# Mixer norms from column statistics: one-column sums and reciprocals, spread back by TensorE, with the first output split into passes

## What was changed

The sums of squares swap their operands: the squares are the weight and one column of ones is moved, so a sum over 128 tokens lies in one column with a token on each partition; five tiles (the last two overlap) make 128x5. Root and reciprocal are taken of these 128x5 columns. TensorE then spreads a column over all partitions with a matmul of the broadcast column and the identity, and the result is read from PSUM (layernorm of b) or copied by ScalarE (a and silu). The first output unit is split: its passes that need only the high part of the moving operand are issued before and between the square sums, those with the low part after them. VectorE adds the last convolution of a in place of GpSimd, and adds a's squares earlier; the low parts of a's chunks are made two before and two after the centring. The copy of the caches is moved on VectorE and ScalarE.

```diff
+        def column_sums(to):
+            return ps_misc[:, 2 * to + 1, HALF:HALF + TILES + 1]
+        def spread_psum(to):
+            return ps_misc[:, 2 * to:2 * to + 2, :].rearrange("p b n -> p (b n)")[:, 0:T]
...
# GpSimd, last chunk of a
                 if part == 2:
+                    if c == WC - 1:
+                        step(times(b, b, rstd[:]))
+                        pool.wait_ge(taps_added, 1)
+                        times(h, h, b).then_inc(ya_made, 1)
+                        continue
...
# TensorE
-                    if q in (2, 3):
-                        pe.wait_ge(std_made, 5 - q)
-                    elif q > 3:
+                    if q == 2:
+                        pe.wait_ge(scaled_b, WC)
+                    elif q == 3:
+                        pe.wait_ge(spread_took, 1)
+                    else:
...
+            def first_out(o, w, mov, k, first=False, last=False):
+                at = (WC * o + k) * P
+                for a in range(2):
+                    ins = nc.tensor.matmul(out_psum(o)[:, a, :], w[:, 0, at:at + P], half(mov[:, k], a),
+                                           start=first, stop=last)
+                return ins
+            def column_sum(squares, to):
+                for t, at in enumerate(TILE_AT + (T - P,)):
+                    for n, src in enumerate(squares):
+                        ins = nc.tensor.matmul(column_sums(to)[:, t:t + 1], src[:, at:at + P], ones[:, 0:1],
+                                               start=(n == 0), stop=(n == len(squares) - 1))
+                ins.then_inc(sum_done, 1)
+            def spread_columns(n, to):
+                pe.wait_ge(col_rstd_made, n + 1)
+                for t, at in enumerate(TILE_AT + (T_PROMPT,)):
+                    size = min(P, T - at)
+                    ins = nc.tensor.matmul(spread_psum(to)[:, at:at + size], rstd_col[:, n, t:t + 1].broadcast_to([P, P]),
+                                           ident[:, P - size:P], start=True, stop=True)
+                ins.then_inc(spread, 1)
...
             channel_sum(lambda c: proj[:, 2 * c], range(WC), WC, 0)
-            channel_sum(lambda c: sq[:, c], range(WC), WC, 1, SQ_X + WC - 1)
+            pe.wait_ge(act_took, N_IN)
+            pe.wait_ge(hi_made, FIRST_OUT + 1)
+            pe.wait_ge(lo_made, FIRST_OUT + 1)
+            for k in range(WC - 1):
+                pe.wait_ge(mov_hi_made, KC + k + 1)
+                for o in range(2):
+                    first_out(o, w_hi, mov_hi, k, first=(k == 0))
+                    first_out(o, w_lo, mov_hi, k)
+            pe.wait_ge(sq_made, SQ_X + 2 * WC - 1)
+            column_sum([sq[:, c] for c in range(WC)], SPREAD_B)
             pe.wait_ge(a_added, 1)
+            pe.wait_ge(mov_hi_made, KC + WC)
+            for o in range(2):
+                first_out(o, w_hi, mov_hi, WC - 1)
+                first_out(o, w_lo, mov_hi, WC - 1)
             pe.wait_ge(sq_made, SQ_X + 2 * WC)
-            channel_sum(lambda n: sq[:, (WC, KC - 1)[n]], range(2), 2, 0)
-            pe.wait_ge(act_took, N_IN)
-            out_unit(0, 0)
+            column_sum([sq[:, WC], sq[:, KC - 1]], SPREAD_A)
+            pe.wait_ge(ident_made, 2)
+            spread_columns(0, SPREAD_B)
+            for k in range(WC):
+                pe.wait_ge(mov_lo_made, KC + k + 1)
+                ins = first_out(0, w_hi, mov_lo, k, last=(k == WC - 1))
+            ins.then_inc(out_half_done, 1)
+            spread_columns(1, SPREAD_A)
+            for k in range(WC):
+                ins = first_out(1, w_hi, mov_lo, k, last=(k == WC - 1))
+            ins.then_inc(unit_done, 1)
             out_unit(0, 1)
             out_unit(0, 2)
             pe.wait_ge(dve_took, WC)
             pe.wait_ge(silu_added, 1)
-            channel_sum(lambda c: sq[:, c], (0,), 1, 1)
+            column_sum([sq[:, 0]], SPREAD_SILU)
             out_unit(0, 3)
+            spread_columns(2, SPREAD_SILU)
...
# ScalarE
-            root(3, 1, 1.0 / WIDTH)
+            def column_root(n, to):
+                act.wait_ge(sum_done, 3 + n)
+                nc.scalar.activation(std_col[:, n], column_sums(to), ACT.Sqrt, bias=eps[:],
+                                     scale=1.0 / WIDTH).then_inc(col_std_made, 1)
+            def take_spread(n, to, out):
+                act.wait_ge(spread, n + 1)
+                nc.scalar.activation(out, spread_psum(to), ACT.Copy).then_inc(spread_took, 1)
+            column_root(0, SPREAD_B)
+            column_root(1, SPREAD_A)
             split_high(first_out, 2)
+            take_spread(1, SPREAD_A, rstd_a)
             split_high(first_out, 3)
-            act.wait_ge(rstd_made, 2)
-            root(4, 0, 1.0 / WIDTH)
...
# VectorE
-            for c in range(WC - 1):
-                mov_low(KC + c, c, proj[:, 2 * WC + 3 * c], par_col("out_a_g", c))
-            dve.wait_ge(sum_done, 2)
...
             for c in range(1, WC - 1):
                 dve.wait_ge(sq_made, SQ_X + c + 1)
                 ins = nc.vector.tensor_tensor(sq[:, WC], sq[:, WC], sq[:, WC + c], ALU.add)
...
+            dve.wait_ge(taps_made, WC)
+            taps, h = [tap_product(WC - 1, k) for k in range(TAPS_A)], proj[:, 2 * WC + 3 * (WC - 1)]
+            step(nc.vector.tensor_tensor(taps[0], taps[0], taps[1], ALU.add))
...
+                                    ALU.add).then_inc(taps_added, 1)
+            for c in range(2):
+                mov_low(KC + c, c, proj[:, 2 * WC + 3 * c], par_col("out_a_g", c))
+            dve.wait_ge(sum_done, 2)
+            for c in range(WC):
+                nc.vector.scalar_tensor_tensor(out=halves(proj[:, 2 * c]), in0=sum_psum(0), scalar=-1.0 / WIDTH,
+                                               in1=halves(proj[:, 2 * c]), op0=ALU.mult, op1=ALU.add).then_inc(centred, 1)
+            for c in range(2, WC):
+                mov_low(KC + c, c, proj[:, 2 * WC + 3 * c], par_col("out_a_g", c))
+            def column_reciprocal(n):
+                dve.wait_ge(col_std_made, n + 1)
+                nc.vector.reciprocal(rstd_col[:, n], std_col[:, n]).then_inc(col_rstd_made, 1)
+            column_reciprocal(0)
+            column_reciprocal(1)
+            dve.wait_ge(spread, 1)
+            dve.wait_ge(centred, WC)
+            for c in range(WC):
+                nc.vector.tensor_tensor(proj[:, 2 * c], proj[:, 2 * c], spread_psum(SPREAD_B), ALU.mult).then_inc(scaled_b, 1)
...
-            reciprocal(2, rstd[:])
-            dve.wait_ge(rstd_made, 2)
-            dve.wait_ge(centred, WC)
-            for c in range(WC):
-                nc.vector.tensor_tensor(proj[:, 2 * c], proj[:, 2 * c], rstd[:], ALU.mult).then_inc(scaled_b, 1)
-            reciprocal(3, rstd_a)
-            dve.wait_ge(rstd_made, 3)
+            dve.wait_ge(spread_took, 1)
             for q in range(KC - 2):
                 add_output(q, rstd_a)
             for c in range(WC):
                 mov_low(KC + WC + c, WC + c, proj[:, 2 * c + 1], par_col("out_b_g", c))
+            column_reciprocal(2)
             for q in range(KC - 2, KC):
                 add_output(q, rstd_a)
-            reciprocal(4, rstd_b)
-            dve.wait_ge(rstd_made, 4)
+            dve.wait_ge(spread_took, 2)
```

More of the change, by code:

```diff
@@ L186, in build @@
         cache_out = sb("cache_out", [P, N_CACHE])
+        std_col = sb("std_col", [P, 3, TILES + 1])
+        rstd_col = sb("rstd_col", [P, 3, TILES + 1])
         mixer = ExitStack()
@@ L284, in build @@
         a_added = sem("a_added")
+        taps_added = sem("taps_added")
+        col_std_made = sem("col_std_made")
+        col_rstd_made = sem("col_rstd_made")
+        spread = sem("spread")
+        spread_took = sem("spread_took")
         silu_added = sem("silu_added")
@@ L398, in tap_product @@
             return nrm[:].rearrange("p k t -> p (k t)")[:, at:at + HIST_A + T]
+        SPREAD_B, SPREAD_A, SPREAD_SILU = 0, 1, 1
+        def column_sums(to):
+            return ps_misc[:, 2 * to + 1, HALF:HALF + TILES + 1]
+        def spread_psum(to):
+            return ps_misc[:, 2 * to:2 * to + 2, :].rearrange("p b n -> p (b n)")[:, 0:T]
         tap_sums = [ps_misc[:, 2 * n:2 * n + 2, :].rearrange("p b n -> p (b n)")[:, 0:HIST_B + T] for n in range(2)]
@@ L404, in out_psum @@
             return sum_psum(q - 2) if q in (2, 3) else unit_psum(q)
+        rstd_a, rstd_b, last_part = proj[:, 2 * WC + 1], proj[:, 2 * WC + 2], (proj[:, 2 * WC + 4], proj[:, 2 * WC + 5])
         @block.sync
@@ L1039, in _ @@
             squares_a(WC - 1)
-            root(3, 1, 1.0 / WIDTH)
+            def column_root(n, to):
[7 more added lines that the diff above has]
+            column_root(1, SPREAD_A)
             split_high(first_out, 2)
+            take_spread(1, SPREAD_A, rstd_a)
             split_high(first_out, 3)
-            act.wait_ge(rstd_made, 2)
-            root(4, 0, 1.0 / WIDTH)
-            act.wait_ge(cache_made, 1)
-            act.dma_start(caches, cache_out[:]).then_inc(cache_saved, 16)
```

(33 more changed lines are left out.)

## What the kernel has to compute

```python
def token_mixers(xn, hist_a, hist_b, w_in, conv_a_w, conv_b_w, conv_b_b, conv_norm_g, conv_norm_b,
                 out_norm_a_g, out_norm_b_g, w_out):
    proj = jnp.einsum('bld,de->ble', xn, w_in)
    h_a, c_a, b_a, v_b, g_b = jnp.split(
        proj, [WIDTH_A, 2 * WIDTH_A, 3 * WIDTH_A, 3 * WIDTH_A + WIDTH_B], axis=-1)
    conv_out_a, new_a = causal_dwconv(hist_a, c_a * h_a, conv_a_w)
    y_a = rmsnorm(b_a * conv_out_a, out_norm_a_g)
    glu = v_b * jax.nn.sigmoid(g_b)
    conv_out_b, new_b = causal_dwconv(hist_b, glu, conv_b_w)
    z = jax.nn.silu(layernorm(conv_out_b + conv_b_b.astype(glu.dtype), conv_norm_g, conv_norm_b))
    y_b = rmsnorm(z, out_norm_b_g)
    y = jnp.einsum('ble,ed->bld', jnp.concatenate([y_a, y_b], axis=-1), w_out)
    return y, new_a, new_b
```

## The kernel as it stood

| | before |
|---|---|
| time, median of 3 runs | 1474.3 us (1473.82 to 1476.02) |
| time of the profiled execution | 1473.8 us |
| its span in the profile | 1472.0 us |
| TensorE busy | 1444.8 us (98%) |
| VectorE busy | 1239.6 us (84%) |
| ScalarE busy | 629.2 us (43%) |
| GpSimd busy | 883.1 us (60%) |
| TensorE's share of the chain that ended last | 84% |

### Profiler output for the unedited kernel

One profiled execution on the slowest core, in us unless ns is written; L12 is line 12 of the kernel. 1 busy time (PEld: TensorE's weight loads), 2 busy tenths in 40 slices (PEclk: granted clock), 3 DMA queues, 4 the chain that ended last, 5 costly groups with the idle time before them and its releaser, 6 DMA issues.

```text
span 1472.0 us, 24979 instructions
## 1 busy us (share of the span) xinstructions
PE 1444.8 (98%) x8568; PEld 1319.7 (90%) x8568; DVE 1239.6 (84%) x2516; ACT 629.2 (43%) x846; POOL 883.1 (60%) x552
## 2 busy tenths in 40 slices
PE   6998989999999999999999999999999999999998
PEld 6998989999999999999999999888888888888886
DVE  7999885898999999587887851799999999999985
ACT  6334543234333333466666654333333333333333
POOL 4687533556888888766667676255545555555510
PEclk9999999999999999999999999999999999999999
DMA  4222212657899999779999999899999999999962
GB/s 183 97 72 71 96 52 98 231 191 245 297 354 342 342 348 341 266 278 359 370 363 365 368 365 381 320 368 385 380 406 377 404 382 394 378 407 376 386 250 90
DMA packets 120259, 433.35 MB, mean 294 GB/s; under 512 B 12384, under 2 KB 12640, under 8 KB 118528
## 3 DMA queue, kind: packets, MB, share of 16 engines
q1 hardware_dynamic: 62592, 212.88, 40.3%
q0 software_dynamic: 46080, 167.79, 29.9%
q10 hardware_dynamic: 11520, 51.93, 8.9%
HBM read 379.34 MB, written 52.69 MB: 294 GB/s over the span
## 4 chain that ended last, share of the span: by engine, by line
PE 84%; DVE 1%; issue 0%; ACT 0%; DVEq 0%; ACTq 0%
PE ps_unit L848 36%; PE ps_misc L917 24%; PE ps_unit L917 12%; PE ps_unit L821 6%; PE ps_misc L883 3%; PE ps_misc L786 1%; PE ps_misc L790 0%; PE ps_unit L773 0%; PE ps_misc L913 0%; DVE gate L1552 0%; DVE gate_parts L1597 0%; PE ps_unit L913 0%; PE ps_misc L902 0%; PE ps_misc L804 0%; PE ps_misc L865 0%
## 5 line engine op out<-in xcount | busy, mean ns | idle before, releaser
L514 POOL TENSOR_TENSOR w_lo<-raw,w_hi 128x1024 fp32r<-128x1024 f32 x172 | 416.4, 2422 | 202.3 <-issue 122.7
L578 POOL DMA_INDIRECT rows<-v_rows,expert x160 | 257.5, 1609 | 242.2 <-DVE sums L1464 162.6
L963 ACT ACTIVATE w_hi<-raw 128x1024 fp32r<-128x1024 f32 x300 | 315.4, 1052 | 44.3 <-ACT act_ring L1138 35.6
L1182 ACT ACTIVATE prod_hi<-prod 128x384 fp32r<-128x384 f32 x128 | 67.3, 526 | 334.5 <-PE ps_unit L917 333.8
L848 PE MATMUL ps_unit<-mov_hi,w_hi 128*128 128x384 f32 x1024 | 204.4, 341 | 0.0
L848 PE MATMUL ps_unit<-mov_hi,w_lo 128*128 128x384 f32 x1024 | 199.9, 337 | 0.0
L848 PE MATMUL ps_unit<-mov_lo,w_hi 128*128 128x384 f32 x1024 | 199.9, 337 | 0.0
L1454 DVE CUSTOM_DVE_ANT_0 rows<-rows,ps_unit 128x1024 f32<-128x1024 f32 x160 | 189.3, 1212 | 4.6 <-DMA rows<-u_rows,expert 4.5
L848 PEld LDWEIGHTS ps_unit<-mov_hi,w_lo 128*128 128x128 f32 x1024 | 181.0, 188 | 0.0
L848 PEld LDWEIGHTS ps_unit<-mov_lo,w_hi 128*128 128x128 f32 x1024 | 180.9, 188 | 0.0
L848 PEld LDWEIGHTS ps_unit<-mov_hi,w_hi 128*128 128x128 f32 x1024 | 177.9, 188 | 0.2 <-issue 0.2
(11 more groups left out here) (257 smaller groups left out, 2564.8 us busy)
## 6 DMA issues: line engine op xcount, KB each, us to landing
raw<-stream SPq DMA_DIRECT2D x300, 512.0 KB, 6.1
acts_dram<-act_ring ACTq DMA_DIRECT2D x64, 384.0 KB, 6.8
gates_dram<-gates ACTq DMA_DIRECT2D x12, 2048.0 KB, 9.8
acts_in<-acts_dram SPq DMA_DIRECT2D x32, 768.0 KB, 8.6
gates_even<-gates_dram SPq DMA_DIRECT2D x12, 1024.0 KB, 12.4
gates_odd<-gates_dram SPq DMA_DIRECT2D x12, 1024.0 KB, 13.0
rows<-u_rows,expert POOLq DMA_INDIRECT x160, 6.8
rows<-v_rows,expert POOLq DMA_INDIRECT x160, 8.3
```

The costliest lines, as they stand in the source:

```text
L514: nc.gpsimd.tensor_tensor(w_lo[:, j, :], raw[:, j, :], w_hi[:, j, :].bitcast(F32), ALU.subtract).then_inc(lo_made, 1)
L578: nc.gpsimd.indirect_dma_start(out=rows[:, n % ROWS_RING, :], out_offset=None, in_=table, in_offset=bass.IndirectOffsetOnAxis(ap=expert[:, ...
L963: nc.scalar.activation(w_hi[:, j, :], raw[:, j, :], ACT.Copy).then_inc(hi_made, 1)
L1182: nc.scalar.activation(prod_hi[:, v % RING], prod[:, v % 2], ACT.Copy).then_inc(prod_hi_made, 1)
```

## Forecast, written ahead of the run

TensorE was taken to bound the changed stretch: third output 4.1 us earlier, plus 0.6 us of later waits, less 1.6 us for the clock, net 3.1 us. Predicted 1471.2 us, between 1468.8 and 1474.4.

## Measured

Change in run time: +0.58%.

| | before | after |
|---|---|---|
| time, median of 6 runs | 1474.37 us (1473.29 to 1476.02) | 1483.37 us (1482.31 to 1484.07) |
| ratio, 95% interval | 1 | 1.0058 (1.0047 to 1.0069) |
| span of the profiled execution | 1472.0 us | 1482.3 us |
| TensorE busy | 1444.8 us | 1457.4 us |
| VectorE busy | 1239.6 us | 1234.4 us |

The kernel became 9.0 us slower; the ratio of the runs is 1.0058. The whole difference lies between 136 and 215 us: behind that stretch TensorE is as full as before.

A forecast was written before the change was run, and what follows sets the result against it.

The forecast's parts named there:

- The clock: On TensorE, a remaining wait of about 2 us, then thin matmuls, may leave part at half speed: 1.6 us in the mean.
- worst case: Centring ends at 148 us; sums, high passes, spreads at half clock (4.5 us more); third output 2.7 us later, about 1477.0 us.
- The price of the columns: On TensorE, 30 one-column and 10 spreading matmuls at 0.14 us each, about 5.6 us, replace 24 wide sums.
- forecast gain: The third output on TensorE starts at 154.3 us, 4.1 us earlier than 158.41.
- The later waits: Removing three 3.5 us reciprocals from VectorE should save another 0.6 us of later waits.
- Centring: On VectorE, expected to end about 145 us, as GpSimd waits during part; squares ready near 145.7 us.
- The forecast's own sum: Six VectorE operations at 1.56 us each, the mean of three contended low parts, would end centring at 148.0 us.
- The 24 early passes: On TensorE, 24 of the first two outputs' 48 matmuls, 3.0 us, fill the wait from 140.5 to 143.5 us.
- nothing behind the stretch is bound by another engine: Behind the changed stretch no other engine bounds, so the net gain of 3.1 us should reach the end.

## Afterwards

### Why the prediction was wrong

**The main cause.** The sums of squares with one moved column took TensorE's granted clock from 1.00 (2.4 GHz) to 0.50 (1.2 GHz). It stayed there for about 20 us (145.8 to 166.2 us) though the engine was busy all the time; nearly 6 us of these lie behind the last one-column sum, in matmuls of 128 and 272 columns. With 128 moved columns in place of one and nothing else changed, the clock was 1.00, the stretch from the first column sum to the third output (the first one whose matmuls the change leaves as they were) shrank from 21.69 to 12.05 us, and the kernel took 1476.15 us instead of 1483.37 us: 7.2 of the 9.0 us lost.

**The clock, mis-sized.** The forecast held that a wait of about 2 us, followed by thin matmuls, may leave part of the stretch at half clock, and put 1.6 us in the mean on it and 4.5 us in its worst case (doubling its own 5.6 us of column work would have added more). It cost 9.6 us in this stretch (21.69 - 12.05). No working stands behind the 1.6 us; its "again" points at the kernel before, where the clock fell in a wait of 3.86 us and was back at 1.00 from 150 us on, while the wide sums still ran. Nor was the wait needed: with it filled by 18 dense matmuls the clock still fell among the one-column sums, and the kernel took 1482.43 us. The Trainium skill, page "TensorE: Matmul & The Clock Gate", Part 1, says that the clock is set by how busy the engine has been recently, and the page "Perfetto Trace Analysis", Matmul Optimizations, advises matmuls back to back in batches. Here the trace agrees only in part: in the kernel before, a wait of 3.86 us was followed by 0.50; but with one moved column, back to back and a busy share of 4.00 in 4.00 us still gave 0.50.

**The price of the columns, mis-sized.** The forecast took 0.14 us for each of 40 matmuls, 5.6 us, from a row of 80 records in 11.1 us, as if one record were one matmul. Those were 40 matmuls: the profile writes two records for one such f32 matmul, as it writes 70 for the 35 column sums. At full clock, with 128 columns, the stretch took 12.05 us; less the forecast's 3.0 us for the 24 other matmuls in it, the sums and spreads took about 9.0 us, 3.4 us more than forecast. The count was there to be checked: the mean sum of conv b has 8 matmuls in the code and 16 records in the row. (The Trainium skill, page "FP8 and Floating Point Precision", TensorE Precision Notes, counts four passes for a true f32 product; the trace shows two records for each, and their measured time is what counts.)

**Even at full clock little of the forecast gain is left.** It was a third output 4.1 us earlier; 3.4 us of that goes to the price of the columns. The run with 128 columns shows what remains: its third output comes 20.83 us after the start of the mean sum, against 21.77 us before, only 0.9 us earlier.

**The later waits.** Forecast: 0.6 us saved by the three reciprocals taken from VectorE. From the third output to the next norm's first sum it took 46.32 us (167.50 to 213.82), before 44.94 us (158.41 to 203.35): 1.4 us more. The sum's start, before and after:

```profile
203.35 1.08 PE L654 MATMUL ps_misc<-sq,ones 128*128 128x272 f32 x4
213.82 1.08 PE L678 MATMUL ps_misc<-sq,ones 128*128 128x272 f32 x4
```

The reciprocals did shrink, from 3.55 to 0.19 us, and TensorE's waits for VectorE in this part with them, from 1.18 us (0.33 + 0.64 + 0.21) to 0.34 us. But a wait of 0.68 us for GpSimd and one of 0.23 us came in, silu's norm put a spread of 1.24 us on TensorE, and its sum takes 1.25 us for 1.08 us.

**What was right.** Centring was forecast to end at about 145 us and the squares at 145.7 us; it ended at 145.07 us, and the column sums began at 145.81 us. (The forecast's own sum gave 148.0 us; the 145 us was a judgement that GpSimd would wait for part of the time, and no run tests that reason.) The 24 early passes filled 3.0 us of the wait. The half clock was named as the way to a loss, though the worst case was put at 1477.0 us. And the other parts of the change are harmless: with wide sums and wide reciprocals put back and the rest kept, the kernel took 1474.45 us, the time of before.

**Where the gain of those parts went.** With wide sums the third output came 5.07 us earlier than before, counted from the mean sum. Then TensorE waited 3.09 us for VectorE, which makes a reciprocal of 3.54 us before it can free the first output's bank, and ran on at half clock for a while behind that wait. From the third output to the next norm's first sum it took 49.31 us, against 44.94 us before, so 4.4 of the 5.07 us were gone again. The forecast's step that nothing behind the stretch is bound by another engine fails as long as the wide reciprocal stays. With the column form, which removes it, and 128 columns no such wait is seen; but there the columns had taken the gain.

**What stays open.** The run with 128 columns is still 1.8 us above before; 0.5 us of that is seen behind the mean sum (0.94 us earlier at the third output, 1.47 us later up to the next norm). The input stage ended 1.45 us later in its profile, and between 136.64 and 138.26 us over all profiled kernels; whether that belongs to the kernels or to the single execution wasn't tried. The stretch lost 9.6 us to the clock and the medians 7.2 us; a profile shows one execution, and the two compared took 1484.07 and 1475.60 us, 8.5 us apart. No number of moved columns between 1 and 128 was tried. Whether dense matmuls between the one-column sums can hold the clock is open too: of five executions with them four took 1486.56 us or more and one, without a profile, 1479.45 us.

### What to carry to other kernels

A sum that moves a single column looks cheap by its columns and isn't: its price here was that of its records (0.125 us each at full clock, two to an f32 matmul), and a run of them took TensorE's clock down for the dense matmuls around it too. If such a form is used, move more columns than needed; here 128 instead of one cost 1.35 us for 1.25 us in silu's ten records at full clock, and gave 7.2 us back in the kernel. Even so the column form gained nothing over the wide sums (1476.15 us, with a before of 1474.38 us). Before pricing a matmul from a row of the profile, divide the row's count by the matmuls that the code issues there.

### What was not expected of the hardware

- A TensorE that is busy without a gap can be taken to half clock: 40 one-column records directly behind dense work, with no wait, began at 1.00 and were at 0.50 before they ended.
- Dense matmuls in between didn't hold the clock: with four of 272 columns behind each of the first four groups of eight thin records of b it fell to 0.50 all the same in the profiled run, which took 1487.04 us.
- Once down, the clock stayed down for a while under dense work: in the changed kernel it was 0.50 until about 166.2 us, nearly 6 us behind the last one-column sum, with TensorE busy throughout.
- The moved columns of these small f32 matmuls are nearly free at full clock: silu's ten records took 1.25 us with one column and 1.35 us with 128.
